# Feed-forward loop of a decoder layer: bank-wise waits for the down output, and weight slots handed back by VectorE

**Trace summary.** One profiled execution on the slowest core, in us unless ns is written; L12 is line 12 of the kernel. 1 busy time (PEld: TensorE's weight loads), 2 busy tenths in 40 slices (PEclk: granted clock), 3 DMA queues, 4 the chain that ended last, 5 costly groups with the idle time before them and its releaser, 6 DMA issues. The chain is left out here.

```text
span 2119.2 us, 27980 instructions
## 1 busy us (share of the span) xinstructions
PE 1880.6 (89%) x10898; PEld 1674.2 (79%) x10898; DVE 1175.4 (55%) x1664; ACT 482.9 (23%) x805; POOL 627.1 (30%) x453
## 2 busy tenths in 40 slices
PE   7998877699998998799849889999999999999985
PEld 6997544356666997788719879999999999999984
DVE  7885588766655339423314678444445444444547
ACT  4021322144445323212203332001000100100011
POOL 3331577410000239511013613232232223223220
PEclk9999899899999999899979989999999999999997
DMA  5215223100000214200082201111111111111102
GB/s 164 85 40 87 90 102 121 45 16 1 1 1 11 92 50 144 108 29 10 0 337 66 87 30 50 40 40 49 40 40 49 40 40 40 49 40 40 49 14 84
DMA packets 42712, 128.37 MB, mean 61 GB/s; under 512 B 12464, under 2 KB 18736, under 8 KB 40016
## 3 DMA queue, kind: packets, MB, share of 16 engines
q1 hardware_dynamic: 40128, 105.72, 14.9%
q0 software_dynamic: 1792, 18.88, 2.4%
q10 hardware_dynamic: 720, 2.79, 0.4%
HBM read 118.81 MB, written 8.56 MB: 60 GB/s over the span
## 5 line engine op out<-in xcount | busy, mean ns | idle before, releaser
L252 POOL CAST w_hi<-raw 128x1024 fp32r<-128x1024 f32 x114 | 136.2, 1195 | 1183.8 <-PE ps L281 621.7
L281 PE MATMUL ps<-xo_hi,w_hi 128*128 128x384 f32 (+1 forms) x1248 | 295.4, 335 | 36.7 <-DVE xo L2499 16.3
L254 POOL TENSOR_TENSOR w_lo<-raw,w_hi 128x1024 fp32r<-128x1024 f32 x114 | 301.2, 2642 | 9.1
L281 PE MATMUL ps<-xo_lo,w_hi 128*128 128x384 f32 (+1 forms) x1248 | 291.6, 332 | 0.0
L281 PE MATMUL ps<-xo_hi,w_lo 128*128 128x384 f32 (+1 forms) x1248 | 291.0, 331 | 0.0
L281 PEld LDWEIGHTS ps<-xo_hi,w_hi 128*128 128x128 f32 x1248 | 219.4, 190 | 43.6 <-issue 35.6
L281 PEld LDWEIGHTS ps<-xo_lo,w_hi 128*128 128x128 f32 x1248 | 220.2, 191 | 0.2
L281 PEld LDWEIGHTS ps<-xo_hi,w_lo 128*128 128x128 f32 x1248 | 219.5, 190 | 0.0
L2454 DVE TENSOR_TENSOR ffn_g_prompt<-ffn_g_prompt,ffn_rstd 128x1024 f32<-128x1024 f32 x22 | 67.8, 3080 | 208.8 <-ACT ffn_g_sample L2334 208.8
L2499 DVE TENSOR_TENSOR xo<-ps,xo 128x768 f32<-128x768 f32 (+1 forms) x160 | 108.4, 719 | 134.9 <-PE ps L281 134.9
L377 DVE SCALAR_TENSOR_TENSOR x<-u_prompt,vecs,x 128x1024 f32<-128x1024 f32 x120 | 164.3, 1369 | 3.1
(11 more groups left out here) (336 smaller groups left out, 3270.3 us busy)
## 6 DMA issues: line engine op xcount, KB each, us to landing
raw<-in_units SPq DMA_DIRECT2D x128, 512.0 KB, 3.2
xs_keys<-in_cache_k_t SPq DMA_DIRECT2D x8, 1024.0 KB, 10.1
xs_vals<-in_cache_v_t SPq DMA_DIRECT2D x16, 512.0 KB, 12.3
x<-in_x_t SPq DMA_DIRECT2D x8, 544.0 KB, 8.8
out_y_t<-x SPq DMA_DIRECT2D x2, 1792.0 KB, 6.6
out_old<-in_x_t ACTq DMA_DIRECT2D x5, 544.0 KB, 3.7
out_old<-in_x_t SPq DMA_DIRECT2D x3, 544.0 KB, 7.4
mla_wq<-in_w_q_t SPq DMA_DIRECT2D x1, 1536.0 KB, 8.5
```

Source lines behind the costliest of these rows:

```text
L252: nc.gpsimd.tensor_copy(K.w_hi[:, s, :], K.raw[:, s, :]).then_inc(K.hi_done[s], 1)
L254: nc.gpsimd.tensor_tensor(K.w_lo[:, s, :], K.raw[:, s, :], K.w_hi[:, s, :].bitcast(F32), ALU.subtract).then_inc(K.split_done[s], 1)
L281: mm = nc.tensor.matmul(out(at, n), w, x(k, at, n), start=first and k == 0 and p == 0, stop=last and k == len(tiles) - 1 and p == 2)
```

**Timings so far.**

| what | value |
|---|---|
| median of three runs | 2127.43 us |
| the profiled execution's own time | 2121.04 us |
| its span | 2119.2 us |
| mean granted TensorE clock of the execution | 0.959 |
| TensorE matmul busy | 1880.6 us (89%) |
| VectorE busy | 1175.4 us (55%) |
| ScalarE busy | 482.9 us (23%) |
| GpSimd busy | 627.1 us (30%) |
| loop iteration from 1500.50 to 1574.70 us: TensorE busy, granted clock | 72.23 us, 1.00 |
| the iteration before the loop settles, 1277 to 1351 us: granted clock | 0.98 |

**Task.**

```python
def conv_glu_ffn(h, buf, p):
    val, gate = jnp.split(h @ p['w_up'], 2, axis=-1)
    gate, new_buf = causal_dwconv(gate, buf, p['w_fdw'], p['b_fdw'])
    return (jax.nn.silu(gate) * val) @ p['w_down'], new_buf
```

**Change tried.** There are three edits in the feed-forward stage.

- The gate unit of `up(2i + 1)` waits for all but the last of the eight added down tiles (tile 6 is the last one in its banks), and the value unit for all eight. `up(2i)` no longer waits on `added` at all.
- `down` no longer drains TensorE after its fourth and eighth tile to raise `unit_used`.
- VectorE raises `unit_used` instead, in `add_down`, once it has seen that the fourth or eighth down tile is done and before it adds that tile.

```diff
 # TensorE, up(f, j, outs)
                 for s in range(2):
                     pe.wait_ge(g_copied if s == 0 else multiplied, f * 4 if s == 0 else f)
-                    pe.wait_ge(added, outs)
+                    if not isinstance(outs, int):
+                        pe.wait_ge(added, outs - 1 + s)
                     pe.wait_ge(K.split_done[s], j + 1)
                     accumulate(...).then_inc(used[s], 1)
 # TensorE, down(f, j, outs), after tile t
                     mm.then_inc(down_done, 1)
-                    if t % DOWN_F == DOWN_F - 1:
-                        nc.tensor.drain().then_inc(used[t // DOWN_F], 1)
 # TensorE, the loop
             with pe.Fori(1, STEPS) as i:
-                up(2 * i, pair(i, 0), i * KD - KD)
+                up(2 * i, pair(i, 0), 0)
                 down(2 * i, pair(i, 1), i * KD - KD)
                 up(2 * i + 1, pair(i, 2), i * KD)
 # VectorE
             def add_down(outs):
                 for t in range(KD):
                     dve.wait_ge(down_done, outs + t + 1)
+                    if t % DOWN_F == DOWN_F - 1:
+                        dve.sem_inc(used[t // DOWN_F], 1)
                     for acc, at, n, a in pieces(K.ps, t % 2):
                         y_at = piece(y[:, t, :], at, n, a)
                         ins = nc.vector.tensor_tensor(y_at, acc, y_at, ALU.add)
                     ins.then_inc(added, 1)
```

**Effect.** The kernel now needs 1.3% less time.

The changed kernel took 2097.53 us (median of 4 runs, 2094.97 to 2100.17) beside 2125.60 us for the kernel before (4 runs, 2122.98 to 2131.55). The ratio is 0.9872, with a 95% interval of 0.9857 to 0.9887: 24 to 30 us faster; the medians are 28.1 us apart. The profiled execution took 2094.97 us, with a span of 2093.1 us.

A forecast was written before the change was run, and what follows sets the result against it. TensorE was taken to bound the feed-forward loop. 0.5 + 1.8 + about 0.15 gave 2.45 us an iteration, 24.5 us for ten: 2127.4 - 24.5 = 2103 us, 8 times in 10 between 2096 and 2112.

The forecast's parts named there:

- The main cause: Feed-forward loop: TensorE, busy 72.23 of 74.2 us an iteration, sets the pace and stops twice; the change removes both stops.
- 0.5 us for the drain: After the fourth down tile: the next matmul group starts 1.01 instead of 0.49 us after its predecessor; 0.5 us an iteration.
- 1.8 us for the wait on tile 7's add: After the eighth down tile: the gate unit starts 2.29 instead of 0.49 us after the last group; 1.8 us an iteration.
- slower first groups behind the stops: After each stop: the first matmul groups are about 0.1 us slower than later ones; about 0.15 us an iteration in the sum.
- a slot is given back no later by VectorE than by a drain: Weight slots: VectorE follows each down tile within 0.2 us, so it gives them back about when the drain did.
- more than 8 us: Split of the next unit's weights: the time it has to spare before slot 0 is read again.
- the wait of `up(2i)` gives nothing: Start of `up(2i)`: the wait taken out there was long fulfilled, so its removal gains nothing.
- VectorE's two increments cost nothing that lies on the path: VectorE in the down tiles: its two increments that give the slots back add no time to the path.
- The rival named as the strongest: Whole loop: never-stopping TensorE granted clock 0.97, adding 22 us, ending about 2125 us or slower; within 0.5% 0.05, slower 0.02.

**Why the prediction was right.**

The forecast was 2103 us with a range of 2096 to 2112 us, and the kernel took 2097.5 us.

- The main cause is as forecast: TensorE set the pace of the loop and stopped twice in an iteration, and both stops are gone. In the changed kernel it is busy for all of the 600 us from 1300 to 1900 us. An iteration went from 74.21 to 71.78 us, 24.3 us over the ten. The forecast had 2.45 us for an iteration and 24.5 us in all.
- The two terms, 0.5 us for the drain and 1.8 us for the wait on tile 7's add, were read from the distance of group starts, not from the idle times that the waits list. That was right: the waits list 0.35 and 1.63 us, and the start-to-start surplus was 0.52 and 1.80 us. The forecast added 0.15 us for slower first groups behind the stops. They were there too, at about 0.11 us (2.43 less 0.52 and 1.80): with the drain after the fourth down tile put back alone an iteration grew by 0.59 us, 0.07 us over that drain's 0.52.
- That a slot is given back no later by VectorE than by a drain also held: GpSimd began to split the next unit 0.20 us after the end of the fourth down tile's last group before, and 0.23 us after it in the changed kernel. The split was done 8.0 us before the gate unit read the slot; the forecast had "more than 8 us". That the wait of `up(2i)` gives nothing held as well: two kernels that differ by it alone both take 73.79 us for an iteration.
- The forecast gave each part a price, and the sum holds only for both together. With the waits changed alone an iteration fell by 1.15 us, and with the slots handed over alone (no drain, all waits as before, VectorE raising the count behind its add) by 0.54 us; that makes 1.69 us, not 2.43. The other 0.74 us come only with both, since the drain after the eighth tile lies under the wait for the add: it costs 0.69 us once the wait is gone, and nothing that shows while the wait is there. The last 0.05 us are what the drain after the fourth tile gives more in the changed kernel (0.59 us) than with the old waits (0.54 us).
- "VectorE's two increments cost nothing that lies on the path" was right for this kernel, but narrowly. They hold back the add behind them by 0.12 us. In the changed kernel the gate unit no longer waits for that add. With the gate unit's wait on tile 7 put back and all else as changed, the kernel took 2129.7 us, slower than the kernel before (ratio 1.0033, interval 1.0021 to 1.0044), since TensorE's idle rose from 1.63 to 1.75 us and the granted clock fell from 1.00 to 0.50 behind it in six of ten iterations of the trace, at 1.53 us each. With the slots handed over alone and the increment ahead of the add it took 2127.6 us, and with the increment moved behind the add 2117.6 us.
- The rival named as the strongest, a clock that falls when TensorE never stops, didn't come: the granted clock was 1.00 from 1300 to 2000 us of the changed kernel's trace. It was built on a granted clock of 0.98 from 1277 to 1351 us of the kernel before. That was no lasting level: it is the mean of 0.57 from 1277 to 1281 us, behind an idle of 1.96 us, and 1.00 from there to 1351 us, and the changed kernel has the same drop at that place. In this loop it is a stop that endangers the clock.
- The forecast lay 5.5 us high. 1.8 us of that is the kernel before, which measured 2125.6 us beside the changed one and not the 2127.4 the sum started from. The loop's gain was right within 0.2 us in the traces (24.5 against 24.3), so the other 3.6 us lie outside the loop or between runs: the interval of the ratio, 24 to 30 us, holds 24.3 at its edge, and in the profiled pair 1.8 us came ahead of the loop, where traces of this study differ by up to 11 us. Whether some timed runs of the kernel before also had halved clocks behind the 1.63 us idle stays open; its one trace has none.

**What to carry to other kernels.**

Price a stop by the distance of group starts on the limiting engine, and price two stops together: one that lies under another is free until the other goes, so that the parts of a change can be worth less than the whole. Wait for the buffer that is written, not for all of them, and let an engine that already waits for the matmuls hand the slot back instead of draining the matmul engine. But put such an increment behind the work that the limiting engine waits for, or make sure nothing waits for that work: here 0.12 us in the wrong place turned a gain of 6 us into a loss of 3 to 6 us.

**What the runs showed of the hardware.**

**An idle of 1.75 us can halve TensorE's clock, and not every time.** Once for each of the ten iterations TensorE stops for VectorE's add of tile 7. In the three traces in which VectorE raises the slot's count ahead of that add and TensorE waits for the add, the idle is 1.75 us, and 12 of 30 stops were followed by a clock of 0.50 (1.2 GHz of 2.4). In two traces, those of the kernel before and of the one with the count raised behind the add, it is 1.63 us, and none of 20 was. From the second iteration on TensorE had been busy for some 71 us ahead of each stop, without a pause except in the kernel before, which has a drain of 0.35 us there. An idle of 1.96 us ahead of the loop, with several short pauses in the 15 us before it, was followed by the lower clock in all eight traces. Where between 1.63 and 1.75 us the difference begins, and whether it would hold in more executions, isn't shown. The Trainium skill, "TensorE: Matmul & The Clock Gate", section "What's actually happening", has the same two levels, 1.2 and 2.4 GHz. It also says that the moment of a change, there the rise at a kernel's start, depends on where the first matmul falls in the free-running cycle of the monitor behind the clock. That of equal stops in one trace some had the drop and some not goes with that, but no run here shows the monitor itself.

**VectorE and GpSimd trade places by a tenth of a microsecond.** In the loop before, VectorE's `hid_lo` subtraction starts at 1574.45 and GpSimd's `w_lo` subtraction at 1574.46 us; they take 1.28 and 3.53 us, against 2.40 us for an undisturbed `w_lo`. In the changed kernel VectorE comes later by the increment, and the order is turned. The timeline of both engines after:

```profile
1491.87 1.35 DVE L2502 TENSOR_TENSOR xo<-ps,xo 128x768 f32<-128x768 f32 x2 [1.73 <-PE ps L281]
1493.14 3.47 DVE L2491 TENSOR_TENSOR ffn_hid_lo<-ffn_hid,ffn_hid_hi 128x1088 fp32r<-128x1088 f32 x1
```

```profile
1493.06 2.40 POOL L254 TENSOR_TENSOR w_lo<-raw,w_hi 128x1024 fp32r<-128x1024 f32 x1
```

GpSimd starts 0.08 us ahead and keeps its 2.40 us; VectorE takes 3.47 us instead of 1.28. Ten times 2.2 us is the 22 us by which VectorE is busier, and ten times 1.1 us is most of what GpSimd is less busy. It costs nothing here: TensorE never waits from 1300 to 2000 us of the changed kernel. By the Trainium skill, "SBUF — State Buffer", section "Who interferes with whom", a VectorE instruction with two SBUF inputs contends with a GpSimd instruction that reads SBUF, for a read interface that they share, and the order of issue decides which one is blocked. Both traces agree: the one that started second took 1.13 us longer (GpSimd) or 2.19 us longer (VectorE), where the first still had 1.27 or 2.32 us to go.
